# A decoder trunk whose modulation products are shared between VectorE and TensorE

### Which function is being tuned?

```python
cs = jax.nn.silu(c)                                  # (1, 1024)
for l in range(DEPTH):                               # DEPTH = 2
    mod = cs @ w_ada[l] + b_ada[l]                   # (1, 1024) @ (1024, 6144)
    sh1, sc1, gt1, sh2, sc2, gt2 = [m[:, None, :] for m in jnp.split(mod, 6, axis=-1)]
    h = x * (1.0 + sc1) + sh1
    ...                                              # three mixers, output projection
    x = layer_norm(DN_ALPHA * x + (1.0 + gt1) * mix, g_ln1[l], b_ln1[l])
    h = x * (1.0 + sc2) + sh2
    y = peer(h, w_pq[l], sub_keys[l], u_tab[l], v_tab[l])
    x = layer_norm(DN_ALPHA * x + (1.0 + gt2) * y, g_ln2[l], b_ln2[l])
```

### What does the change do?

VectorE multiplies the first four row blocks of a chunk by their values of `c` and adds them up, in four operations of 128x512, into a buffer `sums`. TensorE takes each 128x128 piece of the other four blocks as weights against one column of `c`, and adds VectorE's sum by a product with a column of ones; the result stands in columns at once. The row, ScalarE's copy of it and the PSUM bank of the row (`ad`) are gone. VectorE's part, TensorE's part and the bias have slots of their own (three numbers of `ada_slot`), several chunks of the startup move to earlier slots, and chunk 7 loads ahead of the first query weights. In the second layer each half of a place is loaded anew as soon as its own reader is done: the first after VectorE, the second after TensorE.

```diff
 def ada_slot(l, c):
     if l:
-        return 85 + 4.2 * c if c < 10 else (218, 229)[c - 10]
-    return BASE[0] + (0, 1, 2, 3, 28.5, 33.5, 42.25, 49.5, 51.5, 56)[c] if c < 10 else (-12, 2)[c - 10]
+        at = 81.5 + 4.8 * c if c < 10 else (218, 229)[c - 10]
+        return at, at + 2.5, at + 4.5
+    if c >= 10:
+        return ((-12, -10, -9), (2, 3.5, 4.5))[c - 10]
+    at = (0, 1, 2, 3, 8, 24.4, 27.5, 34, 36, 46.5)[c]
+    fill = (0.5, 1.5, 2.5, 3.5, 24.2, 27.3, 32.5, 38.3, 42.3, 50.5)[c]
+    return BASE[0] + at, BASE[0] + fill, BASE[0] + fill + 0.6
...
+        def multiplied(eng, l, c, half):
+            if half:
+                full(eng, ("as", l, c))
+            else:
+                eng.wait_ge(s["sums_ready"], l * ADA_CHUNKS + c + 1)
...
                 for k in range(1, 10):
-                    yield ada_slot(1, k - 1) + 1
-                    full(sp, ("ad", 1, k - 1))
-                    ada_load(1, k)
+                    for half in range(2):
+                        yield ada_slot(1, k - 1)[half] + 0.25
+                        multiplied(sp, 1, k - 1, half)
+                        ada_load(1, k, half)
...
             # ScalarE
-            def modulation(l):
-                for k in range(ADA_CHUNKS):
-                    yield ada_slot(l, k) + 0.75
-                    if k:
-                        full(act, ("as", l, k - 1))
-                    bank = full(act, ("ad", l, k))
-                    copy(rowbuf[:, :], bank[:, :]).then_inc(out_of(("ad", l, k)), 1)
...
             # VectorE
             def modulation(l):
+                for k in range(ADA_CHUNKS):
+                    to = sums[:, k % 2, :]
+                    yield ada_slot(l, k)[0]
+                    if k >= 2:
+                        full(dve, ("as", l, k - 2))
+                    place_, held = ada_place(l, k, 0)
+                    dve.wait_ge(s[f"ada_in{place_}"], 16 * held)
+                    for kk in range(KC // 2):
+                        w = ada_places[place_][:, kk, :]
+                        by = ccol[:, kk:kk + 1]
+                        if kk == 0:
+                            chain(v.tensor_scalar(to, w, by, None, ALU.mult))
+                            continue
+                        chain.sync()
+                        e = v.scalar_tensor_tensor(to, w, by, to, ALU.mult, ALU.add)
+                        if kk < KC // 2 - 1:
+                            chain(e)
+                    e.then_inc(s["sums_ready"], 1)
+
+            def modulation_columns(l):
...
             # TensorE
-            def modulation(l):
-                for k in range(ADA_CHUNKS):
-                    yield ada_slot(l, k)
-                    bank = fill(("ad", l, k))
-                    for kk in range(KC):
-                        ...
-                        if kk in (0, KC - 1):
-                            e = mm(bank[:, :], cpad[:, kk // 4, :], w, start=kk == 0, stop=kk == KC - 1)
-                        else:
-                            mm(bank[q:q + QUAD, :], ccol[:, kk:kk + 1].to_broadcast([P, QUAD]), w,
-                               start=False, stop=False, tile_position=(0, q))
-                    filled(e, ("ad", l, k))
-
             def modulation_columns(l):
                 for k in range(ADA_CHUNKS):
-                    yield ada_slot(l, k) + 1.25
+                    yield ada_slot(l, k)[1]
                     bank = fill(("as", l, k))
-                    taken(pe, ("ad", l, k))
+                    place_, held = ada_place(l, k, 1)
+                    pe.wait_ge(s[f"ada_in{place_}"], 16 * held)
+                    multiplied(pe, l, k, 0)
                     for q in range(ADA_C):
-                        e = mm(bank[:, q:q + 1], rowbuf[:, q * P:(q + 1) * P], pick_rows, start=True, stop=True)
+                        cut = slice(q * P, (q + 1) * P)
+                        for kk in range(KC // 2):
+                            mm(bank[:, q:q + 1], ada_places[place_][:, kk, cut], ccol[:, KC // 2 + kk:KC // 2 + kk + 1],
+                               start=kk == 0, stop=False)
+                        e = mm(bank[:, q:q + 1], sums[:, k % 2, cut], one_column, start=False, stop=True)
                     filled(e, ("as", l, k))
```

More of the change, by code:

```diff
@@ L59 @@
 C_COLUMN = C_HIGH + RUNS
-C_PICKROW = C_COLUMN + PER_QUAD * QUAD
-C_END = C_PICKROW + 1
+C_END = C_COLUMN + PER_QUAD * QUAD
 Z_IDX, Z_COEF = 448, 448 + RUNS
@@ L143, in bank_uses @@
         for c in range(ADA_CHUNKS):
-            at = ada_slot(l, c)
-            use(at, at + 0.75, ("ad", l, c))
-            use(at + 1.25, at + 2, ("as", l, c))
+            use(*ada_slot(l, c)[1:], ("as", l, c))
     for m in range(BLOCKS):
@@ L227, in build @@
         hc = sb("hc", [P, CC, PAD + P])
-        rowbuf = sb("rowbuf", [P, ADA_N])
+        sums = sb("sums", [P, 2, ADA_N])
         cdiag = sb("cdiag", [P, DIAGS, P])
@@ L233, in build @@
         ccol = sb("ccol", [P, KC])
-        cpad = sb("cpad", [P, 2, P])
         cols = sb("cols", [P, 9])
@@ L280, in build @@
         ones = cst[:, C_ONES:C_ONES + P]
-        pick_rows = cst[:, C_PICKROW:C_PICKROW + 1]
+        one_column = cst[:, C_ONES:C_ONES + 1]
         zero_row = cst[0:1, C_FULL:C_FULL + P]
@@ L388, in xn_count @@
             return XN_ORDER.index((which, m)) + 1
-        names = """dve_chain act_chain consts_in c_in x_in cs_ready rows_in cols_made cols_out cpad_ready
+        names = """dve_chain act_chain consts_in c_in x_in cs_ready rows_in cols_made cols_out sums_ready
         ada_in0 ada_in1 ada_in2 ada_in3 ada_in4 ada_in5 ada_in6 ada_in7 cols_ready win_in0 win_in1 win_in2 win_in3 win_in4 win_used small_in
@@ L422, in _, with ada_load @@
         def _(sp):
-            def ada_load(l, c):
-                for half in range(2):
+            def ada_load(l, c, *halves):
+                for half in halves or range(2):
                     to, _ = ada_place(l, c, half)
@@ L448, in output_weights @@
                 yield slot
-                full(sp, after)
+                multiplied(sp, *after, 1)
                 for j in range(WO_SLOTS):
@@ L486, in startup @@
                 small_load(0)
-                full(sp, ("ad", 0, 0))
+                multiplied(sp, 0, 0, 1)
                 ada_load(0, 4)
@@ L492, in startup @@
                 for k in range(5, 7):
-                    full(sp, ("ad", 0, k - 4))
+                    multiplied(sp, 0, k - 4, 1)
                     ada_load(0, k)
-                yield BASE[0] + 25
+                yield ada_slot(0, 4)[1] + 0.1
+                multiplied(sp, 0, 4, 1)
+                ada_load(0, 7)
+                yield BASE[0] + 23
                 for hd in range(2):
                     wpq_load(0, hd)
-                for k in range(7, 10):
-                    yield ada_slot(0, k - 3) + 0.5
-                    full(sp, ("ad", 0, k - 3))
+                for k in range(8, 10):
+                    yield ada_slot(0, k - 3)[1] + 0.1
+                    multiplied(sp, 0, k - 3, 1)
                     ada_load(0, k)
@@ L504, in startup @@
                 ada_load(0, 10)
-                yield ada_slot(0, 10) + 0.5
-                full(sp, ("ad", 0, 10))
+                yield ada_slot(0, 10)[1] + 0.25
+                multiplied(sp, 0, 10, 1)
                 ada_load(0, 11)
@@ L537, in second_layer @@
                 sp.dma_start(sk_raw, sub_keys[1].rearrange("h q n d -> n (h q) d")).then_inc(s["skr_in"], 16)
[L538 to L541, removed]
+                yield BASE[2] + 77
+                full(sp, ("w1", 2))
+                ada_load(1, 10)
+                yield ada_slot(1, 10)[1] + 0.25
+                multiplied(sp, 1, 10, 1)
+                ada_load(1, 11)
                 yield BASE[3] + 90
@@ L558, in stores @@
                     sp.dma_start(out[0, t * P:(t + 1) * P, :], xs[:, t, :]).then_inc(s["out_stored"], 16)
-            upto = in_slot_order(startup(), output_weights(0, BASE[0] + 20, ("ad", 0, 3)), first_keys(),
+            upto = in_slot_order(startup(), output_weights(0, BASE[0] + 20, (0, 3)), first_keys(),
                                  input_weights(1, -62, ("sk3", 0)), query_weights(),
-                                 output_weights(1, 30, ("ad", 0, 11)), second_layer(),
+                                 output_weights(1, 30, (0, 11)), second_layer(),
                                  input_weights(2, BASE[2] - 20, ("pw", 1)),
-                                 output_weights(2, BASE[2] + 33, ("ad", 1, 9)),
+                                 output_weights(2, BASE[2] + 33, (1, 9)),
                                  input_weights(3, BASE[3] - 20, ("sk3", 2)),
-                                 output_weights(3, BASE[3] + 30, ("ad", 1, ADA_CHUNKS - 1)), stores())
+                                 output_weights(3, BASE[3] + 30, (1, ADA_CHUNKS - 1)), stores())
             upto(LAST_SLOT + LAG)
@@ L596, in gather_v @@
                 ).then_inc(v_in[n % VR], 16)
-            full(pool, ("ad", 0, 9))
```

(15 more changed lines are left out.)

### What did one profiled run look like?

The page is one execution under the profiler, slowest core; times in us unless marked ns, Lnnn a source line. Parts: engine busy times, 40 slices in busy tenths (PEclk is TensorE's granted clock), DMA queues, the critical chain, the costliest instruction groups (busy, mean ns, idle before and its releaser), DMA issues.

```text
span 1870.1 us, 16470 instructions
## 1 busy us (share of the span) xinstructions
PE 1330.4 (71%) x5162; PEld 571.7 (31%) x5162; DVE 1021.0 (55%) x3010; ACT 417.3 (22%) x1007; POOL 970.7 (52%) x1028
## 2 busy tenths in 40 slices
PE   6888387978667766897866668797765666666555
PEld 2454233643212222353321223364321222221111
DVE  0011866766633536566665557567576576666641
ACT  1443113531200003253130112263130010010000
POOL 0000565556533444656655565555666666666663
PEclk9888689989778687988987778898977787787767
DMA  9826899989998998999999999998999999999995
GB/s 351 311 74 214 324 383 404 402 293 407 398 378 326 402 352 317 387 393 366 397 400 402 384 403 343 405 378 304 400 365 403 371 349 406 391 390 368 364 370 191
DMA packets 218745, 667.14 MB, mean 357 GB/s; under 512 B 22724, under 2 KB 52132, under 8 KB 218660
## 3 DMA queue, kind: packets, MB, share of 16 engines
q0 software_dynamic: 147456, 536.94, 74.4%
q1 hardware_dynamic: 71204, 129.16, 19.0%
HBM read 664.97 MB, written 1.05 MB: 356 GB/s over the span
## 4 chain that ended last, share of the span: by engine, by line
PE 28%; DMA 24%; POOL 15%; issue 11%; DVE 10%; another core or an unknown queue 7%; ACT 3%; SPq 0%; POOLq 0%; DVEq 0%; ACTq 0%
DMA ring<-in_v_tab,vidx 12%; PE y L1595 9%; POOL ring L593 8%; POOL ring L581 8%; DMA wo<-in_w_ada 7%; DVE ring L1155 5%; DMA ring<-in_u_tab,uidx 5%; PE m L1371 3%; PE m L1307 2%; PE m L1261 2%; PE m L1263 2%; PE qb L1544 2%; PE m L1456 1%; PE m L1381 1%
## 5 line engine op out<-in xcount | busy, mean ns | idle before, releaser
L1595 PE MATMUL y<-ring,place 128*32 128x512 f32 x2048 | 626.7, 745 | 303.8 <-DMA ring<-in_v_tab,vidx 199.5
L1155 DVE SCALAR_TENSOR_TENSOR ring<-ring,hp 128x1024 f32<-128x1024 f32 x512 | 615.9, 1215 | 345.7 <-DMA ring<-in_u_tab,uidx 275.0
L593 POOL DMA_INDIRECT ring<-in_v_tab,vidx x512 | 484.1, 946 | 496.8 <-PE y L1595 282.8
L581 POOL DMA_INDIRECT ring<-in_u_tab,uidx x512 | 486.4, 950 | 381.6 <-DVE uidx L1135 194.2
L1595 PEld LDWEIGHTS y<-ring,place 128*32 128x32 f32 x2048 | 124.2, 124 | 632.5 <-issue 629.4
L1544 PE MATMUL qb<-wpq,hT 128*128 128x256 f32 x512 | 140.4, 414 | 4.0 <-ACT hT L814 3.2
L1544 PEld LDWEIGHTS qb<-wpq,hT 128*128 128x128 f32 x512 | 98.6, 205 | 80.0 <-issue 68.7
L927 DVE TENSOR_TENSOR modc<-m,colT 128x4 f32<-128x4 f32 x24 | 3.9, 161 | 200.5 <-PE m L1273 184.2
L1307 PE MATMUL m<-win,hT 128*128 128x480 f32 x192 | 89.3, 611 | 2.5 <-ACT hT L654 2.5
L724 ACT ACTIVATE cdiag<-cst,wdT 128x128 f32<-128x128 f32 x248 | 77.7, 392 | 18.7 <-PE m L1371 11.2
L626 ACT COPY rowbuf<-m 128x512 f32<-128x512 f32 x24 | 14.1, 586 | 269.4 <-PE m L1261 203.2
(11 more groups left out here) (220 smaller groups left out, 1351.1 us busy)
## 6 DMA issues: line engine op xcount, KB each, us to landing
wo<-in_w_ada SPq DMA_DIRECT2D x30, 1024.0 KB
wpq<-in_w_pq SPq DMA_DIRECT2D x28, 1024.0 KB
win<-in_w_in SPq DMA_DIRECT2D x32, 720.0 KB
ring<-in_w_ada SPq DMA_DIRECT2D x18, 1024.0 KB, 8.6
wo<-in_w_o SPq DMA_DIRECT2D x32, 512.0 KB
ring<-in_u_tab,uidx POOLq DMA_INDIRECT x512
ring<-in_v_tab,vidx POOLq DMA_INDIRECT x512
small<-in_w_uq SPq DMA_DIRECT2D x2, 768.0 KB
```

The lines of the kernel that those rows point to most:

```text
L581: nc.gpsimd.indirect_dma_start(out=ring[:, n % UR, :], out_offset=None, in_=u_flat, in_offset=bass.IndirectOffsetOnAxis(ap=uidx[:, g % 2, ...
L593: nc.gpsimd.indirect_dma_start(out=ring[:, UR + n % VR, :], out_offset=None, in_=v_flat, in_offset=bass.IndirectOffsetOnAxis(ap=vidx[:, g ...
L1155: v.scalar_tensor_tensor(ring[:, n % UR, :], ring[:, n % UR, :], 1.0, HP[:, :], ALU.mult, ALU.mult, accum_out=dots[:, g % 2, k:k + 1]).the ...
L1595: e = mm(Y[n][lo:lo + QUAD, :], place[:, g % 2, run_of(k), :], ring[:, UR + (g * TOPK + k) % VR, n * 512:(n + 1) * 512], start=False, stop ...
```

### How long did it take before?

| | before |
|---|---|
| median of 3 runs | 1866.89 us |
| profiled execution, its own time | 1871.96 us |
| its span in the trace | 1870.1 us |
| TensorE busy (weight loads aside) | 1330.4 us, 71% |
| VectorE busy | 1021.0 us, 55% |
| ScalarE busy | 417.3 us, 22% |
| GpSimd busy | 970.7 us, 52% |
| bytes moved, mean rate | 667.14 MB, 357 GB/s |
| chain that ended last: DMA `wo<-in_w_ada` | 7% of the span |

### Did it help?

Slower: a run takes 1.2% more time than it did.

| | before | after |
|---|---|---|
| median | 1866.09 us (10 runs) | 1887.95 us (10 runs) |
| range of the runs | 1857.98 to 1880.55 us | 1882.52 to 1899.48 us |
| profiled execution, its own time | 1871.96 us | 1880.88 us |
| its span | 1870.1 us | 1879.0 us |
| TensorE products / weight loads busy | 1330.4 / 571.7 us | 1355.8 / 686.9 us |

The kernel became slower: the ratio is 1.0125, 95% interval 1.009 to 1.016, some 22 us of median.

What follows compares the result with a forecast made beforehand. TensorE was taken to bound the startup, and chunk loads beside the gathers the second layer's chunks. From 1867 us, 9 us and 8 us came off: 1850 us, range 1832 to 1868.

Steps and rivals of the forecast that it cites:

- 9 us in the startup: Startup, 68 to 150 us: TensorE is the limit, so about 1.5 us spared per chunk, six chunks, comes off the end.
- 8 us in the second layer: Second layer's ten chunks, 501 to 690 us: halves freed and refilled separately, so TensorE rarely stops for loads; 8 us gained.
- Four pairs took 0.79 us in the kernel before, so the twenty pairs of a chunk should take about 3.95 us: TensorE's one-column products with weight loads, per chunk: about 3.95 us, 0.6 us less matmul time than before.
- The first four chunks wait for DMA and bring nothing: Start of the kernel: the first four chunks are held by DMA, so the change gains nothing there.
- VectorE pays 2.4 us per chunk, and nothing is charged for it: Second layer: four VectorE operations of 512 columns cost 2.4 us per chunk, uncharged since VectorE is busy 15.4 of 40 us.
- The way to a slower time that was named: One-column products lower TensorE's clock and VectorE, waiting in order, holds up gather buffers: 1880 us; chance of slower 0.13.

### Why was the prediction wrong?

The forecast was 1850 us, 17 us faster: 9 us in the startup, 8 us in the second layer. Measured was 1888 us. The main cause is TensorE's clock: its products of one column, each with a weight load, neither raised the clock from the low level at which TensorE starts nor held the full one, so that a pair of weight load and product took 0.43 us instead of 0.20 in most of the startup's chunks; the first gather came at 216.6 instead of 194.7 us, and at 300 us the kernel was 19 gathered tiles, or about 32 us, behind. With 128 columns moved by each of the same products, and nothing else changed but where VectorE reads the result, the first gather came at 181.0 us and the time fell from 1.0125 to 0.9929 of the time before (0.9891 to 0.9967). With the new form in the first layer alone the time was 1.0179 (1.0128 to 1.0231) of that before, in the second alone 0.9957 (0.9926 to 0.9987): the loss lies in the first layer's chunks.

Point by point:

- Four pairs took 0.79 us in the kernel before, so the twenty pairs of a chunk should take about 3.95 us: this step failed. The duration came from a burst of four pairs behind wide products, at the full clock, and was carried over to twenty pairs in a row. The first chunk behind the wide products of the input projection began at that pace and lost it before it was done; a chunk that lay wholly in the low stretch took 8.6 us instead of the 4.55 us of the old form.
- The first four chunks wait for DMA and bring nothing: this failed too. Even before, TensorE went through them from 13.8 to 36.1 us with no wait for DMA that the trace shows. After, four chunks of 8.5 us in a row end at 48.2 us (the chain of after goes on from there to the token rows), 12 us later. The loads behind them then waited as well: in the 28 us from 40 us on the DMA moved 212 GB/s instead of 369.
- What was not foreseen at all is the price to the neighbours: products of the mixing behind a chunk start at the low clock. The chain of the changed kernel, then of the one with 128 columns, which has the same work in the same order:

```profile
90.98 5.17 PE m L1368 x8
...
123.26 3.62 PE m L1396 x16
126.88 4.18 PE m L1386 x24
...
149.90 2.82 PE m L1457 x12
...
172.25 13.99 PE m L1501 x32
```

```profile
71.64 2.78 PE m L1368 x8
...
98.95 1.79 PE m L1396 x16
100.74 2.68 PE m L1386 x24
...
121.34 2.82 PE m L1457 x12
...
136.08 13.99 PE m L1501 x32
```

  The first three groups alone cost 5.17 + 3.62 + 4.18 - 2.78 - 1.79 - 2.68 = 5.7 us more. The starts show where the one column loses its time: the input projection begins at 52.5 instead of 37.5 us, 15 us later, 14 of them from the first four chunks; the distance is 19 us at L1368, 29 us at L1457, 36 us at the output projection (L1501) and at the first gather. Against the kernel before it is 13 us at the input projection, 30 us at 119.9 us of that kernel and 22 us from its output projection on: the growth and the way back hold the moved chunks as well, so the 21.9 us do not split into a sum of single lines.
- What TensorE is spared in the startup comes off the end, 1.5 us for each of six chunks, 9 us: not confirmed. Some 0.9 us of the 1.5 stood for TensorE's wait for ScalarE's copy, and the trace of before has four such waits in these six chunks, 3.3 us in all; in the chunk from which the prices were read, mixing products filled the gap. Where 128 columns kept the clock up, a chunk took 4.46 us, hardly less than 4.55, and yet the first gather came 13.7 us earlier than before. By about 120 us that kernel had five of the six chunks done in the time in which the one before had three, and the clock from 68 to 150 us was 0.94 instead of 0.84: the new order and the clock can both have a part in the 13.7 us, and how large each is was not measured.
- Not in the sum at all: the first layer's last two chunks come behind the first gather. There TensorE takes them at the low clock with the gathered products waiting behind, and they stand in the chain, behind VectorE's sums for them, between the 21.9 us at the first gather and the 32 us at 300 us; how much of these 10 us they cost was not measured by itself. The chain of after:

```profile
234.26 1.84 PE m L1286 x8
236.53 1.71 PE m L1286 x8
...
265.31 1.83 PE m L1286 x8
```

- The second layer gives 8 us, since the halves of a chunk are loaded apart and TensorE rarely stops for them: right in size, as far as the runs tell. With the new form in that layer alone the kernel took 0.9957 (0.9926 to 0.9987) of the time before, 8 us less, 2 to 14 by the interval. The waiting went as forecast: the chain that ended last spent 7% of the span in these loads before, 2% after the change, 2% with the new form in the second layer alone and 7% with it in the first alone. The low clock did not undo the gain there, where the DMA moved 381 GB/s. Which part of the new form brings it (the loads by halves, the wider slots) was not taken apart.
- VectorE pays 2.4 us per chunk, and nothing is charged for it: it pays 0.48 + 3 x 0.75 = 2.7 us, and the gain of the second layer stands in spite of it.
- The way to a slower time that was named, a falling clock and VectorE's waits, with 1880 us and a small chance of any slower time, is half of what happened: the clock fell. VectorE's place in the order does not make the loss, since it stayed when the columns were widened and the loss did not.

### What carries over to other kernels?

A duration taken from a short burst of narrow products holds for the clock at which the burst ran, here 0.20 us a pair behind wide products and 0.43 us in a row of chunks; before it is multiplied, look at the granted clock of the stretch and at what will run there instead of the wide work. Turning wide products into many weight loads with one moving column can, as here, halve TensorE's pace for itself and for what follows, even though its records stay busy. Where a weight load hides a wider product, as here 128 columns in 0.22 us beside one column in 0.20, extra columns whose results nobody reads can be the cheaper form: 0.9929 of the time before against 1.0125.

### What did the runs show of the hardware?

TensorE's records were busy for 10.00 of 10 us, products and weight loads alike, and the granted clock was still 0.50 (120 to 130 us of the changed kernel); the same pairs with 128 columns were as busy from 80 to 90 us and had 1.00. Busy records are thus no sign of a high clock. The Trainium skill, in "TensorE: Matmul & The Clock Gate", Part 1, says that the clock is set by how busy the engine has recently been, at 1.2 or 2.4 GHz; the two levels agree with the 0.50 and 1.00 here, but busy as the trace counts it is not enough, by the row just named.

The float32 weight loads of 128 x 128 slow down with it: 190 to 192 ns from 74 to 78 us of the changed kernel, where the clock is 1.00, and 333 ns from 83.5 to 90 us, where it is 0.50. Over the first layer's chunks in the gather ring, with both levels mixed (minimum, median, maximum in ns):

```profile
L1286 PEld LDWEIGHTS m<-ccol,ring x288: 186/333/338, 14.0 to 160.4; 128*128 128x128 f32 x144
L1286 PE MATMUL m<-ccol,ring x288: 167/352/373, 14.0 to 160.5; 128*128 128x1 f32 x144
```

The clock column itself misled in one stretch: from 14 to 48 us of the changed kernel it shows 1.00, while four pairs took 1.71 us there, as they did where it shows 0.50. By the durations TensorE was at the low level from its first pair until the input projection's wide products, the first of which took up to 1140 ns and the later ones 566; ahead of the first rise or fall that is seen, durations are the better witness.
